# Compressed contraction in 24 steps of 128 rows, and main and rest parts side by side in one matmul

**Trace summary.** The page is one execution under the profiler, slowest core; times in us unless marked ns, Lnnn a source line. Parts: engine busy times, 40 slices in busy tenths (PEclk is TensorE's granted clock), DMA queues, the critical chain, the costliest instruction groups (busy, mean ns, idle before and its releaser), DMA issues.

```text
span 3502.0 us, 39760 instructions
## 1 busy us (share of the span) xinstructions
PE 3475.1 (99%) x17609; PEld 2923.4 (83%) x17609; DVE 1423.8 (41%) x1499; ACT 1192.1 (34%) x1752; POOL 136.1 (4%) x107
## 2 busy tenths in 40 slices
PE   9999999999999999999999999999999999999999
PEld 7788888888888888888888888888888888888887
DVE  4453422337735233332235544223422355552333
ACT  3343422236734222222225343222322233532222
POOL 2110000000000000000000120000000000210000
PEclk9999999999999999999999999999999999999999
DMA  5224232223332332232223112222332223022321
GB/s 158 85 78 140 72 109 96 96 78 103 122 131 68 108 96 96 85 121 96 96 90 83 66 37 97 96 96 98 107 96 96 96 77 103 25 73 97 97 101 55
DMA packets 246335, 325.92 MB, mean 93 GB/s; under 512 B 18321, under 2 KB 215489, under 8 KB 246162
## 3 DMA queue, kind: packets, MB, share of 16 engines
q1 hardware_dynamic: 241376, 308.77, 27.0%
q0 software_dynamic: 4784, 14.59, 1.3%
q10 hardware_dynamic: 2, 0.00, 0.0%
HBM read 321.22 MB, written 2.10 MB: 92 GB/s over the span
## 4 chain that ended last, share of the span: by engine, by line
PE 96%; DVE 2%; ACT 1%; DMA 0%; issue 0%; POOL 0%; SPq 0%; DVEq 0%; ACTq 0%
PE P L560 29%; PE P L562 29%; PE P L561 29%; PE P L695 3%; PE P L565 3%; PE P L720 3%; DVE WR L1551 0%; PE P L988 0%; DVE HT L1559 0%; DVE BIG L1559 0%; PE P L971 0%; ACT WR L1060 0%; DVE STAT L1665 0%; PE P L699 0%; DVE XN L1559 0%; DMA X<-in_x_dram 0%
## 5 line engine op out<-in xcount | busy, mean ns | idle before, releaser
L1551 DVE TENSOR_TENSOR WR<-STG,WR 128x2048 fp32r<-128x2048 f32 (+3 forms) x292 | 650.7, 2231 | 1318.1 <-ACT WR L1060 1317.9
L560 PE MATMUL P<-HT,WR 128*128 128x512 f32 (+1 forms) x3016 | 1122.5, 372 | 2.0 <-DVE HT L1559 1.8
L561 PE MATMUL P<-HT,WR 128*128 128x512 f32 (+1 forms) x3016 | 1119.7, 371 | 0.0
L562 PE MATMUL P<-HT,WR 128*128 128x512 f32 (+1 forms) x3016 | 1119.6, 371 | 0.0
L1060 ACT CAST WR<-STG 128x2048 fp32r<-128x2048 f32 (+3 forms) x324 | 562.0, 1736 | 1054.3 <-PE P L562 1054.1
L560 PEld LDWEIGHTS P<-HT,WR 128*128 128x128 f32 x3016 | 568.7, 189 | 100.5 <-DVE HT L1559 2.1
L562 PEld LDWEIGHTS P<-HT,WR 128*128 128x128 f32 x3016 | 568.8, 189 | 97.5
L561 PEld LDWEIGHTS P<-HT,WR 128*128 128x128 f32 x3016 | 568.9, 189 | 97.1
L560 PE MATMUL P<-WR,HT 128*128 128x512 f32 (+1 forms) x1344 | 523.8, 390 | 2.4 <-DVE BIG L1559 1.7
L562 PE MATMUL P<-WR,HT 128*128 128x512 f32 (+1 forms) x1344 | 520.7, 387 | 0.0
L561 PE MATMUL P<-WR,HT 128*128 128x512 f32 (+1 forms) x1344 | 520.3, 387 | 0.0
(11 more groups left out here) (185 smaller groups left out, 2420.8 us busy)
## 6 DMA issues: line engine op xcount, KB each, us to landing
STG<-in_w_ffn_gu_dram SPq DMA_DIRECT2D x44, 1024.0 KB, 5.1
STG<-in_ffn_w_gate_dram SPq DMA_DIRECT2D x44, 1024.0 KB, 5.1
STG<-in_ffn_w_up_dram SPq DMA_DIRECT2D x44, 1024.0 KB, 5.1
STG<-in_ffn_w_down_dram SPq DMA_DIRECT2D x44, 1024.0 KB, 4.9
STG<-in_w_ffn_down_dram SPq DMA_DIRECT2D x22, 1024.0 KB, 4.8
STG<-in_w_xkv_dram SPq DMA_DIRECT2D x16, 1024.0 KB, 5.4
STG<-in_w_in_dram SPq DMA_DIRECT2D x12, 1024.0 KB, 5.2
STG<-in_w_xq_dram SPq DMA_DIRECT2D x8, 1024.0 KB, 5.1
```

Source lines behind the costliest of these rows:

```text
L560: pe.matmul(o, lh, rh, start=first, stop=False)
L561: pe.matmul(o, lh, rl, start=False, stop=False)
L562: return pe.matmul(o, ll, rh, start=False, stop=last)
L1551: v.tensor_tensor(WR[0:p, n % NWR, 1, cut], STG[0:p, n % NSTG, cut], WR[0:p, n % NWR, 0, cut].bitcast(F32), ALU.subtract).then_inc(ve.sem, ...
```

**Starting point.**

- time, median of 3 runs: 3503.99 us (3502.9 to 3504.07)
- profiled execution: 3503.74 us, span 3502.0 us
- PE (matmuls) busy: 3475.1 us, 99%
- PEld (weight loads) busy: 2923.4 us, 83%
- DVE busy: 1423.8 us, 41%
- ACT busy: 1192.1 us, 34%
- POOL busy: 136.1 us, 4%
- granted TensorE clock: 0.999 of full speed
- chain that ended last: PE 96%, DVE 2%, ACT 1%

**Computes.**

```python
def compress(kv, pos, w1, w2):                 # kv: B, G=2 groups, S=512, dh=96; stride 16
    chunks = kv.reshape(B, G, S // CMP_STRIDE, CMP_STRIDE, dh)
    blocks = jnp.concatenate([chunks[:, :, :-1], chunks[:, :, 1:]], axis=3)   # 31 blocks of 32 rows
    flat = (blocks + pos).reshape(B, G, S // CMP_STRIDE - 1, CMP_BLOCK * dh)  # 32 * 96 = 3072
    return jax.nn.gelu(flat @ w1) @ w2         # w1: 3072 x 96
...
k_cmp = compress(heads(kc), cmp_pos_k, cmp_k_w1, cmp_k_w2)    # in each of the two layers
v_cmp = compress(heads(vc), cmp_pos_v, cmp_v_w1, cmp_v_w2)
```

**Modification.** Four things.

1. The compressed contraction goes in 24 steps of 128 rows instead of 32 of 96. The rows of `w1` are reordered on the host: of every four positions three keep their 96 rows, and the fourth is divided into three thirds of 32 rows that fill partitions 96 to 127. VectorE lays the operand out in the same way, with 10 adds for each operand instead of 4; the zeroing by GpSimd goes away.
2. Forget gate: 32 columns instead of 128 are read, main and rest parts of the weight stand side by side as 64 stationary columns, and two matmuls for each slice (against main and rest of the input) replace three. The two halves of the result are added by VectorE.
3. Memory keys: main and rest of the memory stand side by side as 512 moving columns. For each slice one matmul of 512 columns and one of 256 replace three of 256. ScalarE copies one half of the result, and VectorE adds the other.
4. In the second block's mixer, two casts of weights on ScalarE stand ahead of copies out of PSUM that they followed before, and one small copy of VectorE stands inside the second operand's preparation.

```diff
+def packed_rows():
+    order = []
+    for j in range(32):
+        if j % 4 < 3:
+            rest = (j // 4 * 4 + 3) * 96 + 32 * (j % 4)
+            order += list(range(96 * j, 96 * j + 96)) + list(range(rest, rest + 32))
+    return np.array(order)
...
-            for j in (0, 16):
-                units.append(((s, "w1", z, j), [w1[j * 96:(j + 16) * 96, :].rearrange("(j p) n -> p j n", p=96)], 96, 16, 96))
+            for j in (0, 12):
+                rows((s, "w1", z, j), w1, j, 12, 0, 96)
...
-    cols(("fox", "f"), win, 1536, 128)
+    cols(("fox", "f"), win, 1536, 32)
...
-                        g.wait_ge(*mm.at(before, "group", 2))
-                        po.memset(RB[96:128, 0:3968].bitcast(F32), 0.0).then_inc(pw_zero.sem, pw_zero.up("block_zeros", s))
...
-                feat(wf, 0, 128, b, ("fox", "f"))
+                both = WR[:, U["fox", "f"] % NWR, 0, 0:NK * 64].rearrange("p (k n) -> p k n", k=NK)
+                for k in range(NK):
+                    for z in range(2):
+                        last = pe.matmul(P[0:64, b, :], both[:, k, :], H4(z, k), start=k == 0 and z == 0,
+                                         stop=k == NK - 1 and z == 1)
+                last.then_inc(mm.sem, mm.up("fox", "f"))
...
-                        feat(w, 128 * j, 128, b, (s, "k", i), rhs=mt, n=MEM_L)
+                        both = P[:, b, :].rearrange("p (z n) -> p z n", z=2)
+                        for k in range(NK):
+                            pe.matmul(both, w[0][:, k, 128 * j:128 * j + 128], MT[:, :, k, :], start=k == 0, stop=False)
+                            last = pe.matmul(P[:, b, 0:MEM_L], w[1][:, k, 128 * j:128 * j + 128], MT[:, 0, k, :], start=False,
+                                             stop=k == NK - 1)
+                        last.then_inc(mm.sem, mm.up(s, "k", i))
...
-                    for j0 in (0, 16):
+                    for j0 in (0, 12):
                         w = take((s, "w1", z, j0))
-                        for j in range(16):
+                        for j in range(12):
                             jj = j0 + j
                             last = mm3(P[0:62, b, 0:96], N_BR[:, 0, jj], N_BR[:, 1, jj], w[0][:, j, :], w[1][:, j, :],
-                                       jj == 0, jj == 31)
+                                       jj == 0, jj == 23)
...
+                after((s, "c", 1))
                 head("c", 2, N_KCHEAD(2), N_KCHEAD(3), "kc")
-                after((s, "c", 1))
...
+                    if i:
+                        after((s, "p"))
                     a.copy(N_U[:, i, 16:528], P[:, where[s, "p", i], :]).then_inc(ac.sem, ac.up(s, "pu", i))
-                after((s, "p"))
...
-                ts(z8, P[0:8, where["fox", "f"], :], BF[:, 0:1], None, ALU.add, None, "fox", "z")
+                cp(z8, P[32:40, where["fox", "f"], :])
+                g.wait_ge(*ve.now())
+                stt(z8, P[0:8, where["fox", "f"], :], BF[:, 0:1], z8, ALU.add, ALU.add, "fox", "z")
...
+                    for j in range(2):
+                        i = 2 * c + j
+                        g.wait_ge(*ac.at(s, "k", i))
+                        tt(X_K[:, i, :], X_K[:, i, :], P[:, where[s, "k", i], 0:MEM_L], ALU.add, s, "k", i)
...
-                    for gg in range(2):
-                        src = N_KC[:, z, gg, :].rearrange("p (n y) -> p y n", y=16)
-                        for x in range(2):
-                            tt(bv[:, x, :, gg, :], src[:, :, x:x + 31],
-                               pos[:, x, :].unsqueeze(2).broadcast_to([96, 16, 31]), ALU.add)
+                    for x in range(2):
+                        for gg in range(2):
+                            src = N_KC[:, z, gg, :].rearrange("p (n y i) -> p y i n", y=4, i=4)
+                            tt(bv[0:96, x, :, :, gg, :], src[:, :, 0:3, x:x + 31],
+                               pos[:, x, :, 0:3].unsqueeze(3).broadcast_to([96, 4, 3, 31]), ALU.add)
+                        for i in range(3):
+                            ps = slice(32 * i, 32 * i + 32)
+                            src = N_KC[ps, z, :, :].rearrange("p g (n y i) -> p y i g n", y=4, i=4)
+                            tt(bv[96:128, x, :, i, :, :], src[:, :, 3, :, x:x + 31],
+                               pos[ps, x, :, 3].unsqueeze(2).unsqueeze(3).broadcast_to([32, 4, 2, 31]), ALU.add)
                     ve.name(s, "bv", z)
+                    if z:
+                        hidden(0)
```

More of the change, by code:

```diff
@@ L254, in build, with split_views @@
                                             ("n0", "v", 4), ("n1", "v", 0), ("n1", "v", 4)]}
+        def split_views(n, cut):
+            p, k, w = units[n][2:]
+            if n == U["fox", "f"]:
+                both = WR[:, n % NWR, 0, 0:2 * k * w].rearrange("p (k z n) -> p z k n", k=k, z=2)
+                return both[:, 0], both[:, 1], STG[:, n % NSTG, 0:k * w].rearrange("p (k n) -> p k n", k=k)
+            return WR[0:p, n % NWR, 0, cut], WR[0:p, n % NWR, 1, cut], STG[0:p, n % NSTG, cut]
         low = lambda n: (pl if n in by_pool else ve).at("lo", n)
@@ L305, in build @@
         N_CPT = BIG[0:31, 10240:11264].rearrange("p (q n) -> p q n", q=2)
-        N_BLK = XN[0:96, :, :].rearrange("p a n -> p (a n)")[:, 0:1984]
-        N_BR = RB[:, 0:3968].rearrange("p (s j m) -> p s j m", s=2, j=32)
-        N_BRF = RB[0:96, 0:3968].rearrange("p (s m) -> p s m", s=2)
+        N_BLK = XN[:, :, :].rearrange("p a n -> p (a n)")[:, 0:1488]
+        N_BR = RB[:, 0:2976].rearrange("p (s j m) -> p s j m", s=2, j=24)
+        N_BRF = RB[:, 0:2976].rearrange("p (s m) -> p s m", s=2)
         N_GT = [BC[0:62, 0, 96 * z:96 * z + 96] for z in range(2)]
@@ L464, in finished @@
                         pl.sem, pl.up(s, "on", t, br))
+                g.wait_ge(*pw_zero.at("zeros", s))
                 for i, it, b_, c_, ends in att_steps(s):
@@ L777, in fox @@
                     drop(("fox", "u", c))
-                wf = take(("fox", "f"))
+                take(("fox", "f"))
                 b = where["fox", "f"] = pick(ALL, (ve, ("fox", "z")))
-                feat(wf, 0, 128, b, ("fox", "f"))
+                both = WR[:, U["fox", "f"] % NWR, 0, 0:NK * 64].rearrange("p (k n) -> p k n", k=NK)
[4 more added lines that the diff above has]
+                last.then_inc(mm.sem, mm.up("fox", "f"))
                 drop(("fox", "f"))
@@ L809, in cross @@
                 g.wait_ge(*ve.at("mem", l, "lo", 1, 1))
-                mt = lambda k: (MT[:, 0, k, :], MT[:, 1, k, :])
                 for c in range(4):
@@ L814, in cross @@
                         i = 2 * c + j
-                        b = where[s, "k", i] = pick(ALL, (ac, (s, "k", i)))
-                        feat(w, 128 * j, 128, b, (s, "k", i), rhs=mt, n=MEM_L)
+                        b = where[s, "k", i] = pick(ALL, (ve, (s, "k", i)))
+                        both = P[:, b, :].rearrange("p (z n) -> p z n", z=2)
[4 more added lines that the diff above has]
+                        last.then_inc(mm.sem, mm.up(s, "k", i))
                     drop((s, "k", c))
@@ L839, in cross @@
                     drop((s, "q", c))
+                g.wait_ge(*ve.at(s, "k", 7))
                 last_turn = attend(s, lambda h: ac.at(s, "q", 2 * h + 1), ve.at(s, "v", 3))
@@ L898, in compress @@
                     b = where[s, "cmp", z] = pick(ALL, (ac, (s, "gh", z)))
-                    g.wait_ge(*pw_zero.at("block_zeros", s))
                     g.wait_ge(*ve.at(s, "blk", z))
-                    for j0 in (0, 16):
+                    for j0 in (0, 12):
                         w = take((s, "w1", z, j0))
-                        for j in range(16):
+                        for j in range(12):
                             jj = j0 + j
                             last = mm3(P[0:62, b, 0:96], N_BR[:, 0, jj], N_BR[:, 1, jj], w[0][:, j, :], w[1][:, j, :],
-                                       jj == 0, jj == 31)
+                                       jj == 0, jj == 23)
                         last.then_inc(mm.sem, mm.up(s, "cmp", z, j0))
@@ L1059, in hi @@
                 cut = slice(part * k * w // of, (part + 1) * k * w // of)
-                a.copy(WR[0:p, n % NWR, 0, cut], STG[0:p, n % NSTG, cut]).then_inc(
+                main, _, src = split_views(n, cut)
+                a.copy(main, src).then_inc(
                     ac.sem, ac.up("hi", n, *((part,) if part < of - 1 else ())))
@@ L1279, in cross @@
                         g.wait_ge(*mm.at(s, "k", i))
-                        a.copy(X_K[:, i, :], P[:, where[s, "k", i], 0:MEM_L]).then_inc(ac.sem, ac.up(s, "k", i))
+                        a.copy(X_K[:, i, :], P[:, where[s, "k", i], MEM_L:2 * MEM_L]).then_inc(ac.sem, ac.up(s, "k", i))
                     after((s, "k", c))
@@ L1459, in block_hi @@
                     if z:
-                        g.wait_ge(*mm.at(s, "cmp", 0, 16))
+                        g.wait_ge(*mm.at(s, "cmp", 0, 12))
```

(28 more changed lines are left out.)

**Predicted.** The prediction took TensorE, busy 99% of the span, to bound the kernel. Savings of 5.4 (contraction) + 1.8 (gate) + 1.6 (memory keys) - 0.3 (weight supply) = 8.5 us gave 3495.5 us, range 3493.3 to 3498.3 us.

**Outcome.** New time over old: 0.9979, so close to no change.

The changed kernel takes 3496.37 us (3495.45 to 3497.7) where the kernel before takes 3504.06 us in runs beside it: 7.7 us less, ratio 0.9979, 95% interval 0.9972 to 0.9986. The profiled execution took 3497.25 us.

A forecast was written before the change was run, and what follows sets the result against it.

The forecast's parts named there:

- What bounds the kernel: Wherever the change acts: TensorE, busy 99% at full granted clock, so time is a sum of matmul spacings while weights come.
- The contraction's matmuls: Four compressed contractions: eight steps fewer in each, 32 x 0.170 us, save 5.4 us; fuller rows leave the step unchanged.
- The supply behind the contraction: Casting and subtracting the next weights behind each contraction takes back 0.1 to 0.6 us in all; 0.3 us in the sum.
- The wait itself: Behind the first contraction: TensorE's gap grows from 0.26 to about 0.4 us, with a like one behind the second.
- VectorE's extra adds: Preparation of the contraction's operands: the added work has several us of room, so no cost in the sum.
- The gate: Forget gate: eight of 24 matmuls of 512 columns go, at 0.23 us each, saving 1.8 us.
- The memory keys: Memory keys: columns cost the same; 128 matmuls left out save about 13 ns overhead each, 1.6 us.
- The sum: Whole kernel: 5.4 + 1.8 + 1.6 - 0.3 = 8.5 us saved, giving 3495.5 us.

**Why the prediction came out right, and which of its terms did not.**

- **What bounds the kernel** was read rightly: TensorE, busy 99% of the span at a granted clock of 0.999, before and after. The main cause of the measured 7.7 us is that matmuls were taken off it, above all in the compressed contraction, and that ScalarE's casts and VectorE's small copy were moved so that TensorE did not wait instead. With the gate and the memory keys left as they were, and only the contraction changed (with that new order), the kernel took 3498.26 us against 3503.23 us, 5.0 of the 7.7 us. Fewer steps alone would not have done: with the casts back in their old place the first contraction of a layer took 5.69 us from its first step to the next matmul in 24 steps, as it had in 32, and with the small copy back in its old place the whole gain was gone.
- **The contraction's matmuls.** The prediction took 0.170 us for a step of three matmuls and 32 steps fewer, 5.4 us. The filled rows left the step at 0.170 us; that term held.
- **The supply behind the contraction** (the next unit of weights is cast and subtracted in the slot that comes free as the contraction begins) was named and given too little: 0.3 us for the whole kernel. Four contractions gained 4.19 us in the trace, so 1.25 us went back. The wait itself was foreseen well, about 0.4 us behind each contraction, and 0.47 and 0.42 us were measured. The sum is what failed: before, 0.26 us passed behind the first contraction of a layer and nothing behind the second, so waits of 0.4 us behind all four already take back 1.1 us, and not the 0.1 to 0.6 us that the forecast allowed. Most of it is the second contraction of each layer. Cast and subtraction need 4.3 us from the free slot, and the matmuls only 4.08; the subtraction of a whole unit takes 2.29 us, where the forecast took 2.05 us or a little more, the mean of three in a row of which one is smaller. With the two casts put back behind ScalarE's copies the kernel took 3499.99 us, and the idle time behind the first contraction rose from 0.31 to 1.47 us.
- **The small copy** (VectorE takes 96 x 62 values of the first compressor's hidden layer out of PSUM, 0.22 us, and TensorE needs them for its next small matmul) was not in the sum. VectorE's extra adds were said to have several us of room. For the operand that they prepare this is so: it is complete at 1907.3 us, and its first matmul starts at 1915.7 us. It is not so for the small copy behind them: the preparation of the second operand went from four adds in 3.78 us to ten in 6.65 us, they end at 1904.1 us, and the copy's result is wanted at 1904.6 us. With the copy put back behind the whole preparation, its subtraction included, TensorE idled 2.71 us in each layer and the kernel took 3505.75 us, no faster than before. Placed after the adds, as in the change, the copy is in time, and TensorE's earlier wait of 0.3 us for it is gone too: 0.4 us gained in each layer, 0.8 us that the forecast did not have and that hid part of its other errors.
- **The gate** was given 1.8 us for eight matmuls fewer at 0.23 us. It gained 1.35 us: the matmuls end at 88.95 us, but the next work needs a PSUM bank that VectorE frees only at 89.26 us.
- **The memory keys** are the term that was sized worst: 1.6 us forecast, 0.62 us measured. The forecast took 13 ns for each of 128 matmuls left out, from 0.227 us for 512 columns and 0.120 us for 256. But the pair of one 512- and one 256-column matmul came to 0.353 us, not 0.347, against 0.360 us before, and the gaps between units grew by about 0.1 us a layer. Done as eight and eight instead of in turn, the pair costs 0.349 us, in one execution. Why the last 2 ns stay is open.
- The Trainium skill, on its page "TensorE: Matmul & The Clock Gate", section "Wait — 56ns, not 53.3ns?", gives back-to-back matmuls N / 2.4 GHz plus about 2.5 ns; 128 fewer would save an estimated 0.3 us by that. In this kernel's matmuls the columns agree (0.107 us for 256 more) and the fixed part does not (13 ns by the two spacings), and the measured saving of 0.62 us lies between the two.
- **The sum** of 8.5 us against 7.7 measured is near partly by luck, because the misses have both signs: the keys 1.0, the supply 0.95 and the gate 0.45 us too much, the small copy 0.8 us too little. The terms as measured make 7.0 us; the trace has 0.4 us more in small shifts elsewhere, and the rest of the 7.7 us has no place in it. A clock step at the start makes single executions differ by about 1 us: the first 24 matmuls took 5.3 us in the profiled execution after and 4.3 us in the one before.

**What to carry to other kernels.**

When TensorE is the bound, price a change by the spacing of its matmuls in the stretch itself, and then ask for each shortened stretch how long the next operand takes from the moment its slot is free: below that (here 4.3 us), fewer matmuls save nothing, and with half of them left out this kernel was 4.5 us slower than with all, as some of the idle stretches brought the lower clock. Packing rows fuller moves work to the engine that lays them out; look for the smallest instruction that waits behind that work and place it ahead. A helper's reordering can be worth as much as the change it accompanies: the place of one copy of 0.22 us decided over all of the gain here.

**What the runs showed of the hardware that was not expected.**

- **An idle stretch of TensorE can cost more than its length.** After idle times of 2.35 us (first contraction, half of the steps left out) and 2.71 us (small copy put back) the granted clock fell from 1.00 to 0.67 and 0.60 in the windows behind, and matmuls of 512 columns started 0.43 us apart instead of 0.227, the lower level, 1.2 instead of 2.4 GHz. Of the six idle stretches of 2.30 to 2.71 us in these two profiled executions four added 1.5 to 1.7 us each, and two, in the last layer of the kernel with half of the steps, added nothing: there the granted clock stayed at 1.00. What decides between the two is open, and the times of both kernels spread over 3.9 us where the changed kernel's spread over 2.3. After 1.47 us of idle time (casts put back) the spacing stayed at 0.23 us. The Trainium skill says on "TensorE: Matmul & The Clock Gate", section "What's actually happening", that the throttled state is the default and activity releases it, with 1.2 and 2.4 GHz as the two states; the spacings agree with both levels.
- **The start of the kernel varies in the same way.** With the same instructions, the first 24 matmuls of 256 columns started 0.21 us apart throughout in the profiled execution of the changed kernel, while in that of the kernel before the first ones were 0.12 us apart and later ones 0.21. The spacing tells it; in the changed kernel the granted clock recorded for this stretch is 1.00 all the same. That is 0.8 to 1.0 us, nearly half of the spread of 2 us between executions of one kernel.
- **The preparation's adds are dear.** They read one operand with a stride of 16 elements and repeat the other along the innermost axis. After and before (all of them by tile: ns min/median/max, then first and last start, forms):

```profile
L1591 DVE TENSOR_TENSOR XN<-BIG,POS x40: 569/577/805, 1867.6 to 2906.3; 32x248 f32<-32x248 f32 x24, 96x372 f32<-96x372 f32 x16
```

```profile
L1559 DVE TENSOR_TENSOR XN<-BIG,POS x16: 991/1006/1022, 1868.6 to 2907.3; 96x496 f32<-96x496 f32 x16
```

  Twice the elements on each partition (496 against 248) cost 0.43 us more, about 1.7 ns for each, where the subtractions of weights, which read both operands without gaps, cost 1.05 ns for each (2.29 us for 2048, 1.22 us for 1024 on each partition); whether the stride or the repeated operand costs the difference was not separated. Six of the ten adds fill only 32 partitions, so the repacked operand costs 2.9 us more than the old one though it holds no more data. The Trainium skill has (N+151)/0.96 ns for an fp32 add on "VectorE: DVE Perf Modes", in its section "The TRN2 errata — SBUF-src ops pay a fixed extra latency per instruction"; an estimate by it is 0.67 us for 496 elements, and the trace, with 1.0 us, does not agree.
